# The gather reads x2 itself, more expert rows are placed ahead, and the values are centred early

**Profile.** One profiled execution on the slowest core, in us unless ns is written; L12 is line 12 of the kernel. 1 busy time (PEld: TensorE's weight loads), 2 busy tenths in 40 slices (PEclk: granted clock), 3 DMA queues, 4 the chain that ended last, 5 costly groups with the idle time before them and its releaser, 6 DMA issues.

```text
span 783.9 us, 9827 instructions
## 1 busy us (share of the span) xinstructions
PE 618.1 (79%) x4263; PEld 377.8 (48%) x4263; DVE 178.5 (23%) x375; ACT 109.3 (14%) x238; POOL 28.8 (4%) x79
## 2 busy tenths in 40 slices
PE   7999999999999999999956647646656656556555
PEld 6888865988888888474313113113113113123111
DVE  1548466760100353144100001001001001001002
ACT  2324051341011020132000000000000000000002
POOL 8200000020000000000000000000000000000000
PEclk9999999999999999999978869869869879879879
DMA  9824420042343269689999999999999999999994
GB/s 373 375 108 159 163 108 1 4 163 108 126 164 140 107 258 421 246 326 405 427 434 431 435 431 427 431 430 433 435 435 430 428 433 430 431 433 438 430 402 184
DMA packets 18193, 245.80 MB, mean 314 GB/s; under 512 B 1904, under 2 KB 1904, under 8 KB 8816
## 3 DMA queue, kind: packets, MB, share of 16 engines
q1 hardware_dynamic: 17984, 245.05, 75.4%
q10 hardware_dynamic: 144, 0.26, 0.1%
q0 software_dynamic: 32, 0.00, 0.0%
HBM read 244.26 MB, written 1.05 MB: 313 GB/s over the span
## 4 chain that ended last, share of the span: by engine, by line
PE 58%; DMA 35%; SPq 3%; DVE 2%; issue 1%; ACT 0%; POOLq 0%; DVEq 0%
DMA ring<-in_exp_w_dram 34%; PE ps L575 27%; PE ps L999 9%; PE ps L1041 4%; PE ps L894 4%; SPq L468 2%; PE ps L689 2%; PE ps L714 1%; PE ps L584 1%; PE ps L703 1%; PE ps L673 1%; PE ps L1015 1%; PE ps L975 1%; SPq L405 1%; DMA arena<-in_head_dram 0%
## 5 line engine op out<-in xcount | busy, mean ns | idle before, releaser
L999 PE MATMUL ps<-ring,xg 128*32 128x512 f32 x500 | 136.7, 728 | 58.4 <-DMA arena<-in_exp_w_dram 58.4
L575 PE MATMUL ps<-hT,ring 128*128 128x256 f32 x704 | 154.0, 380 | 0.1
L575 PEld LDWEIGHTS ps<-hT,ring 128*128 128x128 f32 x704 | 133.4, 190 | 19.7 <-issue 1.3
L999 PE MATMUL ps<-late,xg 128*32 128x512 f32 x224 | 63.8, 734 | 49.7 <-DMA ring<-in_exp_w_dram 49.7
L999 PEld LDWEIGHTS ps<-ring,xg 128*32 128x32 f32 x500 | 31.5, 131 | 113.0 <-DMA arena<-in_exp_w_dram 64.5
L1041 PE MATMUL ps<-ring,hidT 128*32 128x512 f32 x204 | 57.2, 696 | 15.4 <-DMA arena<-in_exp_w_dram 15.4
L999 PE MATMUL ps<-arena,xg 128*32 128x512 f32 x224 | 65.8, 754 | 0.0
L1772 DVE TENSOR_TENSOR hid<-silu,ps 128x512 f32<-128x512 f32 x8 | 5.5, 687 | 258.6 <-PE ps L999 258.6
L999 PEld LDWEIGHTS ps<-late,xg 128*32 128x32 f32 x224 | 15.5, 131 | 96.6 <-issue 75.2
L1041 PE MATMUL ps<-late,hidT 128*32 128x512 f32 x96 | 26.1, 706 | 17.7 <-DMA ring<-in_exp_w_dram 17.7
L1041 PE MATMUL ps<-arena,hidT 128*32 128x512 f32 x140 | 32.8, 665 | 0.9 <-DVE hidT L1777 0.9
(11 more groups left out here) (339 smaller groups left out, 720.1 us busy)
## 6 DMA issues: line engine op xcount, KB each, us to landing
ring<-in_exp_w_dram SPq DMA_DIRECT2D x19, 4096.0 KB, 20.8
arena<-in_exp_w_dram SPq DMA_DIRECT2D x10, 4096.0 KB, 28.9
ring<-in_trunk_dram SPq DMA_DIRECT2D x18, 2048.0 KB, 8.3
late<-in_exp_w_dram SPq DMA_DIRECT2D x9, 4096.0 KB, 19.4
ring<-in_exp_w_dram SPq DMA_DIRECT2D x5, 2048.0 KB, 14.0
arena<-in_exp_w_dram SPq DMA_DIRECT2D x11, 512.0 KB, 10.1
late<-in_exp_w_dram SPq DMA_DIRECT2D x8, 512.0 KB, 6.8
late<-in_exp_w_dram SPq DMA_DIRECT2D x2, 2048.0 KB, 11.0
```

The lines of the kernel that those rows point to most:

```text
L575: mm = pe.matmul(b[:, i * T:(i + 1) * T], w[:, k, (c0 + i) * P:(c0 + i + 1) * P], rhs[:, k, :], start=(k == 0), stop=(k == nk - 1))
L999: mm = pe.matmul(ps[strip(e), 4 + g, :], xg[b][:, k, strip(e)], w, start=(k == 0), stop=(k == KD - 1))
```

**Timings so far.**

| what | value |
|---|---|
| median of the runs | 784.34 us |
| the profiled execution | 785.59 us, span 783.9 us |
| TensorE busy | 618.1 us (79%) |
| VectorE, ScalarE busy | 178.5 us, 109.3 us |
| moved by all transfers | 245.80 MB, mean 314 GB/s |
| from 440 us to the end | 143.02 MB, mean 416 GB/s |
| granted TensorE clock, mean | 0.905 |

**Computes.**

```python
# RWKV branch: 8 heads of 64, y is linear in v for given r, w, k, a
y = wkv7_scan(r_h, heads(decay), k_h, v_h, -kk, kk * a_h)
mu = jnp.mean(y, axis=-1, keepdims=True)
var = jnp.mean(jnp.square(y - mu), axis=-1, keepdims=True)
y = ((y - mu) * lax.rsqrt(var + LNX_EPS)).reshape(B, S, W) * lnx_g + lnx_b
...
merged = jnp.sum(gates * proj, axis=2).astype(x.dtype)
x = x + merged @ w_out[l]
h2 = rmsnorm(x, norm2_g[l])
x = x + hier_moe(h2, ...)      # 32 experts, each token takes 2 of the 8 of its group
...
return rmsnorm(x, final_norm_g)
# an expert block: (jax.nn.silu(xb @ w1[e]) * (xb @ w3[e])) @ w2[e], 1024 -> 512 -> 1024
```

**Modification.**

- The gather matmuls read `x2`; the factor of the norm (`rstd2`) is multiplied into the selection by VectorE (`scale_choice`), after the 0/1 choice. `xhat` is no longer written. The selection of the first quad is made a second time without the factor for the weights of the outputs.
- The rows of w1 and w3 and the second norm's vector are laid out in another order on the host, to suit; the bytes are the same.
- `borrowed1` (1 MiB, rows 2 to 5 of the third expert's w3) moves from over `qk` to over `gm` and is loaded after the last merge. A new place `borrowed2` (0.75 MiB) over six constant tables takes down rows of the third and fourth expert. `y_rows` and `hidT` move to over `gm`.
- The final norm's vector goes to over `hT`, and is loaded and broadcast only in the last quad.
- The mean over each head's 64 values is taken from `vn` before the scan (`center_values`), so the two matmuls `mu0`, `mu1` on the output and their subtraction go.

```diff
-    plan += [("mu0", 1), ("mu1", 1), ("gB0a", 0), ("gB0b", 0), ("va0", 1), ("va1", 1)]
+    plan += [("gB0a", 0), ("gB0b", 0), ("va0", 1), ("va1", 1)]
...
-        y_raw, y_cen = ch(blk(8)), ch(blk(9))
+        y_cen = ch(blk(9))
+        head_sum = [small[:, 24:32], small[:, 32:40]]
...
-        xhat = gm[:, 0].rearrange("p k t -> p (k t)").rearrange("p (t k c) -> p t k c", t=TT, k=KD)
-        final_b = sb("final_b", [P, D], over="level_mask")
+        final_b = sb("final_b", [P, D], over="hT")
...
-        y_rows = sb("y_rows", [P, D], over="qk")
-        hidT = sb("hidT", [P, HC, QUAD * CAP], over="qk", skip=D)
+        y_rows = sb("y_rows", [P, D], over="gm")
+        hidT = sb("hidT", [P, HC, QUAD * CAP], over="gm", skip=D)
...
-        borrowed = [sb("borrowed0", [P, 1024], over="hT", skip=1024), sb("borrowed1", [P, 2048], over="qk")]
+        borrowed = [sb("borrowed0", [P, 1024], over="hT", skip=1024), sb("borrowed1", [P, 2048], over="gm"),
+                    sb("borrowed2", [P, 1536], over="head_ones")]
...
             part_dma(sp, early_half[0], half_in[0], 2, 1, 0, 2, 0)
+            rows_dma(sp, borrowed[2][:, 0:1024], down2_in, 2, 2, 3, 4)
+            rows_dma(sp, borrowed[2][:, 1024:1536], down3_in, 2, 3, 0, 0.5)
             sp.wait_ge(full, FULL["gB1b"])
             second_up(3)
             sp.wait_ge(full, FULL["pB3"])
             first_quarter(3)
             second_up(0)
+            sp.wait_ge(s["merged_ok"], 8)
+            rows_dma(sp, borrowed[1][:], borrowed_in, 1, 2, 2, 6)
...
             rows_dma(sp, borrowed[0][:], borrowed_in, 1, 2, 0, 2)
-            sp.wait_ge(s["xhat_ok"], 2)
-            sp.wait_ge(s["x2_read"], 1)
-            rows_dma(sp, borrowed[1][:], borrowed_in, 1, 2, 2, 6)
             sp.wait_ge(s["first_k0"], 1)
-            rows_dma(sp, single_place[0][:, 0:1024], down2_in, 2, 2, 3, 4)
-            rows_dma(sp, single_place[0][:, 1024:2048], down3_in, 2, 3, 0, 1)
+            rows_dma(sp, single_place[0][:, 0:1536], pair_in[0], 2, 3, 0.5, 2)
             sp.wait_ge(s["first_done"], 1)
-            rows_dma(sp, single_place[0][:, 2048:PIECE], pair_in[0], 2, 3, 1, 3)
-            sp.wait_ge(s["first_done"], 2)
-            rows_dma(sp, single_place[1][:, 0:1024], pair_in[0], 2, 3, 3, 4)
+            rows_dma(sp, single_place[0][:, 1536:3584], pair_in[0], 2, 3, 2, 4)
             sp.wait_ge(s["first_done"], 3)
             whole_dma(sp, single_place[3], pair_in[1], 0, QUAD + 1)
...
+            g.wait_ge(s["last_quad"], 1)
             g.dma_start(final_b[0:1, :], final_norm_g.rearrange("(o d) -> o d", o=1)).then_inc(s["nf_in"], 16)
             g.wait_ge(s["nf_in"], 16)
             nc.gpsimd.partition_broadcast(final_b[:], final_b[0:1, :]).then_inc(s["bcastf_ok"], 1)
...
-            wait_drained(pe, "vn0", "vn1")
+            need("vcen_ok", 2)
...
-            wait_drained(pe, "Y0", "Y1e", "Y1o")
-            for i in range(2):
-                b = open_fill(f"mu{i}")
-                close_fill(f"mu{i}", pe.matmul(b, head_ones[:], blk(8)[:, i * 512:(i + 1) * 512], start=True, stop=True))
...
-                        mm = pe.matmul(ps[:, FIRST_BANKS[q], kk * P:(kk + 1) * P], xhat[:, t, 2 * q + kk, :],
+                        mm = pe.matmul(ps[:, FIRST_BANKS[q], kk * P:(kk + 1) * P],
+                                       x2[:, t, (2 * q + kk) * P:(2 * q + kk + 1) * P],
                                        selp[:, t, :, :].rearrange("p e c -> p (e c)"), start=(t == 0), stop=(t == TT - 1))
...
+                    pe.wait_ge(s["selp_ok"], i + 2)
                     gather(0, 6)
...
+            wait_drained(a, "Y0", "Y1e", "Y1o")
+            a.activation(blk(12), blk(9), ACT.Square).then_inc(s["ysq_ok"], 1)
             need("merged_ok", 4)
-            wait_drained(a, "mu0", "mu1")
-            a.activation(blk(12), blk(9), ACT.Square).then_inc(s["ysq_ok"], 1)
...
-                need("rstd2_ok", t + 1)
-                a.activation(xhat[:, t, :, :], x2[:, t, :].rearrange("p (c k) -> p k c", k=KD), ACT.Copy,
-                             scale=rstd2[:, t:t + 1]).then_inc(s["xhat_ok"], 1)
...
-                    a.activation(small[:, 58:59], small[:, 4:5], ACT.Sqrt)
+                    a.activation(small[:, 58:59], small[:, 4:5], ACT.Sqrt).then_inc(s["last_quad"], 1)
...
+            def center_values(c):
+
+                rows = vn[:, c, :].rearrange("p (h d) -> p h d", h=H)
+                wait_drained(v, f"vn{c}")
+                v.tensor_reduce(head_sum[c], rows, AX.X, ALU.add).then_inc(s["vsum_ok"], 1)
+                need("vsum_ok", c + 1)
+                v.scalar_tensor_tensor(out=rows, in0=head_sum[c].unsqueeze(2).to_broadcast([P, H, DH]), scalar=-1.0 / DH,
+                                       in1=rows, op0=ALU.mult, op1=ALU.add).then_inc(s["vcen_ok"], 1)
+
             for n in range(16):
+                if n in (6, 10):
+                    center_values(n // 4 - 1)
                 wait_full(v, f"sc{n}")
...
-                                ALU.is_equal).then_inc(s["selp_ok"], 1)
+                                ALU.is_equal).then_inc(s["choice_ok"], 1)
+
+            def scale_choice():
+
+                rows = selp[:].rearrange("p t e c -> p t (e c)")
+                v.tensor_tensor(rows, rows, rstd2[:].unsqueeze(2).to_broadcast([P, TT, QUAD * CAP]),
+                                ALU.mult).then_inc(s["selp_ok"], 1)
...
             choose(cand, slice(0, QUAD))
+            need("choice_ok", 1)
+            scale_choice()
...
+            v.wait_ge(s["first_gathered"], 4)
+            need("selp_ok", 1)
+            choose(cand, slice(0, QUAD))
             need("wts_ok", 1)
-            need("selp_ok", 1)
+            need("choice_ok", 2)
             weigh(slice(0, QUAD))
...
+                    v.wait_ge(s["selw_ok"], i + 2)
+                    scale_choice()
```

More of the change, by code:

```diff
@@ L132, in trunk_and_experts @@
         bkn = sb("bkn", [P, 2, BW])
-        sig_g = sb("sig_g", [P, T])
         gm = sb("gm", [P, 2, KD, T])
@@ L139, in trunk_and_experts @@
         head_ones = sb("head_ones", [P, P])
-        causal = sb("causal", [P, 4, P])
         level_mask = sb("level_mask", [P, 6, 2, 64])
         dist = sb("dist", [P, T])
+        sig_g = sb("sig_g", [P, T])
+        state = sb("state", [P, CT, DH])
         count_inv = sb("count_inv", [P, CT, 16])
+        causal = sb("causal", [P, 4, P])
         shared_sb = sb("shared_sb", [P, SHARED])
@@ L154, in trunk_and_experts @@
         asum = sb("asum", [P, TT, H])
-        state = sb("state", [P, CT, DH])
         iota_slot = sb("iota_slot", [P, QUAD, CAP])
@@ L222, in trunk_and_experts @@
         selT = [sb(f"selT{b}", [P, T], over="bkn", skip=512 + 256 * b) for b in range(2)]
-        scratch = sb("scratch", [P, 512], over="hT")
+        scratch = sb("scratch", [P, 512], over="poolw")
         silu = sb("silu", [P, HID], over="lora_up")
@@ L239, in trunk_and_experts @@
         early_place = blk(8, 4)
-        borrowed = [sb("borrowed0", [P, 1024], over="hT", skip=1024), sb("borrowed1", [P, 2048], over="qk")]
+        borrowed = [sb("borrowed0", [P, 1024], over="hT", skip=1024), sb("borrowed1", [P, 2048], over="gm"),
+                    sb("borrowed2", [P, 1536], over="head_ones")]
         early_half = [blk(12, 2), gm[:, 1].rearrange("p k t -> p (k t)")]
-        FIRST_BANKS = (6, 5, 7, 6)
+        FIRST_BANKS = (6, 7, 5, 6)
         full = ctx.enter_context(nc.semaphore("full"))
@@ L258, in trunk_and_experts @@
                 "bcastf_ok selp_ok selw_ok gathered selT_full tanh_ok lora_ok sq_ok "
-                "v_ok bonin_ok ar_ok prob_ok pool_ok ysq_ok sigg_ok merged_ok xhat_ok rstd2_ok rwg_ok cs_in "
-                "scattered xga_ok xgb_ok first_gathered first_x0 first_x1 first_x2 first_x3 first_k0 x2_read wo4_half "
+                "v_ok bonin_ok ar_ok prob_ok pool_ok ysq_ok sigg_ok merged_ok rstd2_ok rwg_ok cs_in "
+                "scattered xga_ok xgb_ok first_gathered first_x0 first_x1 first_x2 first_x3 first_k0 choice_ok last_quad wo4_half "
                 "group_done selT_ok hid_ok hid_full hidT_ok y_ok const_ok ssq k_ok norm_ok "
-                "logw_ok exps_ok smax_ok exp_ok x2ssq x2bias eexp_in eexp_ok silu_ok "
+                "vsum_ok vcen_ok logw_ok exps_ok smax_ok exp_ok x2ssq x2bias eexp_in eexp_ok silu_ok "
                 "fssq fbias froot frstd_ok scaled_ok outd_ok outa_ok outp_ok last_half last_y0 last_y1 first_done "
@@ L343, in rows_dma @@
             cols = 1024 if kind == 2 else 512
-            sp.dma_start(place, expert_pair(kind, e // 2)[:, e % 2 * PIECE + k0 * cols:e % 2 * PIECE + k1 * cols]).then_inc(
+            sp.dma_start(place, expert_pair(kind, e // 2)[:, e % 2 * PIECE + int(k0 * cols):e % 2 * PIECE + int(k1 * cols)]).then_inc(
                 arrived, 16)
@@ L353, in up2_row, with down23_half @@
             return single_place[6][:, (k - 6) * 512:(k - 5) * 512]
-        def down23_row(e, k):
```

(46 more changed lines are left out.)

**Outcome.** Change in run time: -0.21%.

The changed kernel took 783.54 us (median of 11 runs, 781.61 to 784.88), the kernel before in the same rounds 784.55 us (11 runs, 783.81 to 785.98). The ratio is 0.9979, 95% interval 0.9971 to 0.9988: 1.65 us faster (784.55 x 0.0021), between 0.9 and 2.3 us. The two medians alone stand 1.01 us apart, which lies inside that interval. The profiled execution of the changed kernel took 782.39 us, span 780.6 us, a quick one of its runs; the spans of the two traces (783.9 and 780.6 us) therefore overstate the gain.

The account below looks back on a forecast made before the run. The end was taken to move with the expert stream's start, released by TensorE. Terms of -1.73, +0.48 and -0.1 to 0.3 us gave about -1.4 us; with 0.2 us added for the tail's risk, 783.1 us was expected, range 782.0 to 785.0.

Parts of the forecast that it names:

- the two mean matmuls: Matmuls between the attention's output projection and the RWKV gates on TensorE; removing them was to save 1.73 us.
- the scaling of the selection: Before the first gather, the selection is chosen and then scaled: about 0.48 us longer on TensorE's path.
- the stream's start sets the end: From 360 us expert transfers run near their limit, so the end moves with the 2 MiB issue at 358.50 us.
- 1.75 MiB brought forward: Rows put into the idle transfers at 325 to 333 us: 4.3 us of transfer, not counted as gain.
- a leftover queue: At the stream's start, the new 2 MiB freed from bytes still queued ahead: at most some 0.3 us gained.
- The terms on TensorE's path: Ahead of the stream's release: 1.73 us off for the mean matmuls, about 0.48 us on for scaling the selection.
- dropping the copy of x2 with the norm's factor: ScalarE's 2.16 us copy from 344.37 us ended before the selection at 348.6, so removing it gives nothing.
- The centring of the values: About 1.4 us twice on VectorE, in idle stretches of 1.69 us of the score loop: costs nothing.
- The tail: Final norm's vector fetched after the last hidden tile, broadcast by 775.3 us, slack to about 776.1; 0.2 us added for risk.
- The feared case: Final norm's load lands 5 us or more late behind weight queues, end about 786.5 us; slower by over 0.2%: chance 0.10.

**Why the prediction was right.**

**The main cause.** The gain of 1.65 us (ratio 0.9979, interval 0.9971 to 0.9988) comes from the two mean matmuls that left TensorE's path through the trunk, less the scaling of the selection that was put into it. With the mean matmuls and their subtraction put back into the changed kernel, and all else of the change kept, it took 785.59 us against 783.46 us of the changed kernel on the same chip, and against 785.0 us of the kernel before: the whole gain was gone. In the traces the stretch from the A branch's first matmul to the issue that starts the stream of expert weights fell from 108.34 to 107.08 us, 1.71 us off for the matmuls and 0.45 us on for the scaling. The scaling was not taken out by itself in any run; its price is read from the traces.

**That the stream's start sets the end** was the frame of the forecast, and it held. With eight more matmuls in the trunk the issue that starts the stream came 6.86 us later, and the kernel took 789.84 us, 6.4 us more than the changed kernel's 783.46 us. From that issue to the end it was 424.6 to 425.9 us in all six traces, whatever was done ahead of it. In this part the transfers ran at 431 to 432 GB/s from 400 to 740 us. The Trainium skill works out a ceiling of 435 GB/s from the ports through which the transfers reach SBUF ("DMA: Bandwidth & Descriptors", the section "Where 436 GB/s comes from"), and the traces come within 1% of it. The same section of the Trainium skill lets HBM bind transfers from HBM to SBUF at about 358 GB/s; the 431 to 432 GB/s measured here, with one core at work, lie above that, and the measurement decides.

**That 1.75 MiB brought forward are worth next to nothing** held too, against the plain reading that 1.84 MB fewer at 430 GB/s save 4.3 us. With the changed kernel's rows issued late again it took 783.59 us against 783.46 us. The rows fill a hole at 324 to 333 us and leave one at 348 to 350 us (14 GB/s) and around 356 us (139 GB/s), since the next 2 MiB wait for TensorE to finish with their place. The rows were issued ahead of that wait in the kernel before, too, at 348.83 us and from 351.75 us on, against 358.50 us, so the same bytes are on their way when the stream starts. Counted to 4 us behind the stream's issue, from 34 us ahead of it, 10.3 MB moved with the rows early and 10.4 MB with them late. And with the rows late in both, the changed kernel stood 1.4 us below the kernel before (783.59 against 785.0 us), the stretch from the A branch to the stream's issue being 1.26 us shorter. The forecast put 0.1 to 0.3 us on a leftover queue that the 2 MiB would no longer stand behind; the 0.13 us between the medians are within the scatter of the runs, so whether that term exists stays open.

**The terms on TensorE's path.** The forecast was 1.73 us off for the two matmuls; the traces have 1.71 (1.72 when they were put back). It was 0.48 us on for the second step of the selection, which multiplies the norm's factor in; the traces have 0.45 to 0.46. That dropping the copy of x2 with the norm's factor gave nothing, as forecast, follows from the same sum: 1.71 less 0.45 is all of the 1.26 us. The centring of the values, which replaces the mean matmuls, was to cost nothing. It took 0.68 + 0.69 us of VectorE twice, less than its idle 1.69 us each time, and the score matmuls kept their pace (20.85 us for that part in both kernels, 112.11 to 132.96 us before and 111.57 to 132.42 us now).

**The tail.** The final norm's vector is now fetched at the end. The forecast had its broadcast end 12.0 us after the fetch is issued, as it did in the trunk, and set 0.2 us aside for the risk. It ended 8.25 us after it (759.57 to 767.82 us) and was wanted at 770.63 us, and from there to the end of the span it was 10.0 us in both kernels, so the term is zero. The feared case, a small load stuck behind the queued weights, did not come: it landed in 5.2 us while the transfers ran at 387 GB/s.
**The size.** The forecast, 783.1 us from 784.34 us, was a gain of 1.2 us, and the measured one is 1.65 us (0.9 to 2.3 us). The terms on TensorE's path were off by 0.03 us at most. The other two terms, 0.1 to 0.3 us off for the leftover queue and 0.2 us on for the tail, have no run behind them and cancel each other; that the sum stands so near the 1.26 us of the traces owes that much to luck. The other 0.4 us of the measured gain are less than its interval, and no row accounts for them. The forecast gave the larger chance, 0.52, to a time within 0.2% of the kernel before, and 0.38 to a gain of more; the measured 0.21% lies just beyond that line, and its interval (0.12 to 0.29%) has the line inside.

**What to carry to other kernels.**

Ahead of a saturated stream, find the issue that starts it and what releases it. In this kernel work on the releasing engine's path counted about in full at the end (1.72 us in the trace were 2.1 us of time, 6.86 us were 6.4 us). Before bytes brought forward are counted as gain, look whether they were already issued ahead of that release: here they were, and to issue them earlier still only moved the hole in the transfers. And for gains this small, compare the length between two fixed points inside the traces (from the A branch to the stream's issue it was 107.08 us in three traces) rather than the spans, which differed by up to 3.3 us between executions of one kernel.

**What was not expected.**

- Executions of one kernel differ by up to 3.3 us (12 runs, 781.56 to 784.83 us) at the same mean granted clock (0.908 for both of these), while from the A branch to the stream's issue three traces agree to 0.01 us. Part of the scatter lies ahead of the A branch, whose first matmul came at 248.91, 249.25, 249.99 and 249.13 us in four traces with the same work ahead of it. From the stream's issue to the end these four differ by 0.2 us only (424.6 to 424.8 us). That is less than the 3.3 us of all executions, and where the rest of the scatter lies these traces do not show. What makes it was not looked for.
- Pauses with no releaser turn up on TensorE in the triangular levels of one trace (0.36 us in the second of the changed kernel) and not of another (its first), and the levels took 17.0 to 17.8 us over the six traces. The 0.7 us between the kernel before and the changed one there, taken as an effect of the change, would have been added to its gain.
- Putting the mean back cost 2.1 us between medians, 0.4 us more than the 1.72 us of the trace. That lies within the intervals of the two ratios (0.9969 to 0.9992, and 0.9999 to 1.0016). In the traces the stretch from the stream's issue to the end is 1.3 us longer with the mean back (425.9 against 424.6 us); whether that is more than scatter stays open.
